# Moving the norm of the differential branch and the output gate of a state-space stage into its chunk steps

### What is the reference?

```python
    df_o = diff_attention(dq, dk_all, dv_all, lam)
    df_out = (rmsnorm(df_o, lp['df_subln']) * (1.0 - lam_init)).reshape(b, L, DF_HEADS * DF_V)

    h0 = ctx['ssm'] if latent else jnp.zeros((b, 2, SSM_HEADS, SSM_P, SSM_N), h.dtype)
    ssm_out, ssm_state = ssd_mixer(s_x, s_z, s_b, s_c, s_dt, h0, lp)
...
    # in ssd_mixer:
    xbc = jax.nn.silu(depthwise_conv(jnp.concatenate([s_x, s_b, s_c], axis=-1), lp['ssm_conv_w'], lp['ssm_conv_b']))
...
    y = y_f + rev(y_b) + lp['ssm_d'][:, None] * x4
    y = rmsnorm(y.reshape(b, L, SSM_HEADS * SSM_P) * jax.nn.silu(s_z), lp['ssm_norm'])
```

### What does the change do?

On ScalarE the square root of the differential norm moves behind the conv's tanh and the logarithm; the second gate tanh and the fourth weight split move behind the token copies. On VectorE the scaling of the mean square moves behind the convolution; the reciprocal and multiply, done in two pieces of 640 columns in the opening, are done in four pieces of 320 columns at the ends of chunk steps 3 to 6; the output gate moves to the end of step 7; two weight splits stand later by a few instructions.

```diff
--- before.py
+++ after.py
@@ -1258,19 +1258,19 @@
             gates.split_hi(act, 0)
             gates.split_hi(act, 1)
             act.activation(dsq, df, ACT.Square).then_inc(df_sq_ready, 1)
-            act.wait_ge(df_ms_ready, 1)
-            act.activation(drstd, drstd, ACT.Sqrt).then_inc(df_root_ready, 1)
             act.wait_ge(conv_ready, 1)
             act.activation(th[:], xc[:], ACT.Tanh, scale=0.5).then_inc(conv_tanh, 1)
             gates.tanh(act, 0)
             gates.split_hi(act, 2)
-            gates.tanh(act, 1)
-            gates.split_hi(act, 3)
             act.wait_ge(dt_one, 1)
             act.activation(dtl[:], dte[:], ACT.Ln).then_inc(dt_ln, 1)
+            act.wait_ge(df_ms_ready, 1)
+            act.activation(drstd, drstd, ACT.Sqrt).then_inc(df_root_ready, 1)
             for t in range(NT):
                 act.wait_ge(tok_turned, t + 1)
                 act.activation(xtok[:, t, :], ps[:, tok_bank(t), 0:384], ACT.Copy).then_inc(tok_copied, 1)
+            gates.tanh(act, 1)
+            gates.split_hi(act, 3)
 
             def repeat(s):
 
@@ -1410,11 +1410,6 @@
             for c in range(4):
                 if c in (1, 2):
                     gates.split_lo(v, c - 1)
-                if c == 3:
-                    v.wait_ge(df_sums_done, 1)
-                    v.tensor_scalar(drstd[:, :, 0:SAMPLE], ps[:, 4:7:2, :], 1.0 / 64, EPS, ALU.mult, ALU.add)
-                    v.tensor_scalar(drstd[:, :, SAMPLE:T], ps[:, 5, 0:2 * PROMPT].rearrange("p (a b) -> p a b", a=2), 1.0 / 64, EPS,
-                                    ALU.mult, ALU.add).then_inc(df_ms_ready, 1)
                 w = [vec[:, V_CW + 4 * tap + c:V_CW + 4 * tap + c + 1] for tap in range(3)]
                 link(v.tensor_scalar(xc[:, c], sx[:, c, 0:CW], w[0], vec[:, V_CB + c:V_CB + c + 1], ALU.mult, ALU.add))
                 link(v.scalar_tensor_tensor(out=xc[:, c], in0=sx[:, c, 1:1 + CW], scalar=w[1], in1=xc[:, c], op0=ALU.mult, op1=ALU.add))
@@ -1425,36 +1420,42 @@
                     chain.mark(ins)
             v.wait_ge(dt_exp, 1)
             v.tensor_scalar(dte[:], dte[:], 1.0, None, ALU.add).then_inc(dt_one, 1)
-            def scale_df(c):
-                link(v.reciprocal(drstd[:, c], drstd[:, c]))
-                chain.mark(v.scalar_tensor_tensor(out=df[:, c], in0=df[:, c], scalar=sub[:, 0:1], in1=drstd[:, c],
+            v.wait_ge(df_sums_done, 1)
+            v.tensor_scalar(drstd[:, :, 0:SAMPLE], ps[:, 4:7:2, :], 1.0 / 64, EPS, ALU.mult, ALU.add)
+            v.tensor_scalar(drstd[:, :, SAMPLE:T], ps[:, 5, 0:2 * PROMPT].rearrange("p (a b) -> p a b", a=2), 1.0 / 64, EPS,
+                            ALU.mult, ALU.add).then_inc(df_ms_ready, 1)
+
+            def scale_df(c, half):
+                a = slice(half * (T // 2), (half + 1) * (T // 2))
+                v.wait_ge(df_root_ready, 1)
+                link(v.reciprocal(drstd[:, c, a], drstd[:, c, a]))
+                chain.mark(v.scalar_tensor_tensor(out=df[:, c, a], in0=df[:, c, a], scalar=sub[:, 0:1], in1=drstd[:, c, a],
                                                   op0=ALU.mult, op1=ALU.mult))
 
-            v.wait_ge(df_root_ready, 1)
+            def gate_z():
+                v.wait_ge(z_tanh, 1)
+                link(v.tensor_scalar(thz, thz, 0.5, 0.5, ALU.mult, ALU.add))
+                link(v.tensor_tensor(sz[:], sz[:], thz, ALU.mult))
+
             link(v.tensor_scalar(sub[:], vec[:, V_SUB:V_SUB + 1], vec[:, V_LI + 1:V_LI + 2], None, ALU.mult))
-            scale_df(0)
             v.wait_ge(conv_tanh, 1)
 
             link(v.tensor_scalar(th[:], th[:], 0.5, 0.5, ALU.mult, ALU.add))
             v.tensor_tensor(xc[:], xc[:], th[:], ALU.mult).then_inc(conv_silu, 1)
-            gates.split_lo(v, 2)
-            gates.split_lo(v, 3)
             v.wait_ge(dt_ln, 1)
             link(v.scalar_tensor_tensor(out=dt[:], in0=dtu[:], scalar=0.0, in1=dtl[:], op0=ALU.max, op1=ALU.add))
             v.scalar_tensor_tensor(out=a8[:], in0=dt[:], scalar=-1.0, in1=ea[:].unsqueeze(1).broadcast_to([P, NT, 8]),
                                    op0=ALU.mult, op1=ALU.mult).then_inc(a_ready, 1)
-            v.wait_ge(z_tanh, 1)
-            link(v.tensor_scalar(thz, thz, 0.5, 0.5, ALU.mult, ALU.add))
-            link(v.tensor_tensor(sz[:], sz[:], thz, ALU.mult))
+            gates.split_lo(v, 2)
             v.wait_ge(conv_silu, 1)
             for c in range(2):
                 for t0, t1, src in ((0, SAMPLE, 0), (SAMPLE, T, SAMPLE + 2)):
                     chain.mark(v.tensor_scalar(y[:, c, t0:t1], xc[:, c, src:src + t1 - t0],
                                                vec[:, V_SD + c:V_SD + c + 1], None, ALU.mult))
+            gates.split_lo(v, 3)
             v.wait_ge(cum_done, 1)
             cum = ps[:, 2, 0:40].rearrange("p (d a b) -> p a d b", d=2, a=NT)
             chain.mark(v.tensor_scalar(nac[:].rearrange("p a (d b) -> p a d b", d=2), cum, -1.0, None, ALU.mult))
-            scale_df(1)
             for t in range(NT):
                 v.wait_ge(bc_done, t + 1)
                 for dr, tri in ((0, C_LE), (1, C_GE)):
@@ -1523,6 +1524,10 @@
                         gates.split_lo(v, j + 2)
                 if s >= 2:
                     update(s - 2)
+                if 3 <= s < 7:
+                    scale_df(*divmod(s - 3, 2))
+                if s == 7:
+                    gate_z()
             v.wait_ge(y_added, 2 * NS)
             v.tensor_tensor(y, y, sz[:], ALU.mult).then_inc(gated_ready, 1)
             v.wait_ge(ysum_done, 1)
```

### What did one profiled run look like?

One profiled execution on the slowest core, in us unless ns is written; L12 is line 12 of the kernel. 1 busy time (PEld: TensorE's weight loads), 2 busy tenths in 40 slices (PEclk: granted clock), 3 DMA queues, 4 the chain that ended last, 5 costly groups with the idle time before them and its releaser, 6 DMA issues. The chain is left out here.

```text
span 2987.6 us, 44986 instructions
## 1 busy us (share of the span) xinstructions
PE 2748.5 (92%) x18016; PEld 2173.5 (73%) x18016; DVE 1982.2 (66%) x2649; ACT 1453.5 (49%) x1708; POOL 433.4 (15%) x164
## 2 busy tenths in 40 slices
PE   6998999697798999999999899996978899999997
PEld 5996778596786666666689777886967766666664
DVE  3216556756737988999752374666656489988897
ACT  3214444432225777777541144443322367777773
POOL 1000000010012333433010000000100223333320
PEclk9999999898998999999999999998989799999998
DMA  8202112134948999999742111121277399999994
GB/s 314 71 29 90 54 55 66 48 92 165 384 153 296 376 390 386 386 392 383 278 158 72 54 52 56 58 63 55 85 263 259 141 333 388 383 389 386 387 390 146
DMA packets 374814, 636.67 MB, mean 213 GB/s; under 512 B 12800, under 2 KB 124416, under 8 KB 373632
## 3 DMA queue, kind: packets, MB, share of 16 engines
q1 hardware_dynamic: 368704, 614.13, 56.7%
q0 software_dynamic: 5952, 20.32, 2.8%
HBM read 588.80 MB, written 50.86 MB: 214 GB/s over the span
## 5 line engine op out<-in xcount | busy, mean ns | idle before, releaser
L2379 DVE TENSOR_TENSOR w_lo<-expert_raw,w_hi 128x2048 fp32r<-128x2048 f32 x382 | 863.8, 2287 | 72.0 <-ACT w_hi L2318 71.5
L2318 ACT ACTIVATE w_hi<-expert_raw 128x2048 fp32r<-128x2048 f32 x384 | 736.3, 1918 | 285.9 <-PE ps L2211 271.4
L2209 PE MATMUL ps<-w_hi,xe_hi 128*80 128x512 f32 x1024 | 407.9, 398 | 0.0
L2210 PE MATMUL ps<-w_lo,xe_hi 128*80 128x512 f32 x1024 | 404.0, 395 | 0.0
L2211 PE MATMUL ps<-w_hi,xe_lo 128*80 128x512 f32 x1024 | 401.0, 392 | 0.0
L2170 POOL DMA_INDIRECT h<-tok_rows,rows x32 | 271.5, 8484 | 217.9 <-DMA sum_rows<-h,rows 182.0
L1663 PE MATMUL ps<-branch_mix_hi,merge_w_hi 128*128 128x320 f32 x512 | 167.7, 328 | 52.0 <-DVE merge_w_lo L1777 44.9
L2211 PEld LDWEIGHTS ps<-w_hi,xe_lo 128*80 128x80 f32 x1024 | 152.4, 149 | 86.3 <-issue 1.6
L872 PE MATMUL ps<-h_hi,attention_gate_w_hi 128*128 128x320 f32 x640 | 207.0, 323 | 6.2 <-DVE attention_gate_w_lo L859 6.2
L2209 PEld LDWEIGHTS ps<-w_hi,xe_hi 128*80 128x80 f32 x1024 | 152.4, 149 | 80.2 <-issue 1.4
L2210 PEld LDWEIGHTS ps<-w_lo,xe_hi 128*80 128x80 f32 x1024 | 152.6, 149 | 77.4 <-issue 1.2
(11 more groups left out here) (353 smaller groups left out, 5410.0 us busy)
## 6 DMA issues: line engine op xcount, KB each, us to landing
expert_raw<-in_exp_w_gate SPq DMA_DIRECT2D x64, 2048.0 KB, 11.1
expert_raw<-in_exp_w_up SPq DMA_DIRECT2D x64, 2048.0 KB, 10.7
expert_raw<-in_exp_w_down SPq DMA_DIRECT2D x64, 2048.0 KB, 11.5
mod_raw<-in_mod_w SPq DMA_DIRECT2D x18, 2048.0 KB, 12.5
in_raw<-in_w_mix SPq DMA_DIRECT2D x20, 1024.0 KB, 5.8
attention_gate_raw<-in_w_in SPq DMA_DIRECT2D x80, 256.0 KB, 3.5
gate_tanh_back<-gate_rows SPq DMA_DIRECT2D x64, 320.0 KB, 8.2
gate_rows<-cq SPq DMA_DIRECT2D x40, 320.0 KB, 2.3
```

The source lines that it names most:

```text
L2209: pe.matmul(ps[0:SLOTS, bank, :], hi[:, k, :], whi[:, s, w, :], start=(k == 0), stop=False)
L2210: pe.matmul(ps[0:SLOTS, bank, :], hi[:, k, :], wlo[:, s, w, :], start=False, stop=False)
L2318: act.activation(whi[:, (2 * i + kh) % SPLIT], raw[:, i % RAW, KH * kh:KH * kh + KH], ACT.Copy).then_inc(hi_ready, 1)
L2379: v.tensor_tensor(wlo[:, s], raw[:, i % RAW, KH * kh:KH * kh + KH], whi[:, s].bitcast(F32), ALU.subtract).then_inc(lo_ready, 1)
```

### What were the times without the change?

| what | value |
|---|---|
| time, median of 3 runs | 2990.41 us (2988.62 to 2992.1) |
| time of the profiled execution | 2989.46 us |
| span of its trace | 2987.6 us |
| TensorE busy | 2748.5 us (92%) |
| VectorE busy | 1982.2 us (66%) |
| ScalarE busy | 1453.5 us (49%) |
| GpSimd busy | 433.4 us (15%) |
| `ssm` of layer 0, first VectorE instruction to the last | 553.23 to 716.26 us |
| `ssm` opening, layer 0, to the first `exp_cum` | 553.23 to 598.57 us |

### Did it help?

Change in run time: -0.59%.

The changed kernel takes 2973.12 us (median of 5 runs, 2969.31 to 2974.57) against 2990.41 us before (again the median of 5 runs, 2988.62 to 2992.1); the ratio is 0.9941, with a 95% interval of 0.9928 to 0.9954. It is faster by 17.3 us. The span of its trace is 2971.3 us (before: 2987.6).

What follows compares the result with a forecast made beforehand. VectorE and the gate matmuls waiting for each other bound the opening, TensorE the chunk steps. 8.8 us gained less 0.5 us given back, over two layers, made 16.6 us, so 2973.8 us; predicted 2974 us, range 2967 to 2982.

Steps and rivals of the forecast that it cites:

- Masked products 8.8 us earlier per layer: End of the opening: the masked B-C products were to start near 583.5 us in place of 592.32.
- the start of the third gate half: Opening: the second gate tanh behind the token copies, with one more table load, holds this half back to about 579 us.
- They don't add up: Opening: the times of the parts moved out don't simply sum; walking the waiting line gives 8.8 us per layer.
- the wait with the scaling: Opening, ahead of the last convolution piece: 4.3 us between pieces leave; the scaling of 1.5 us returns behind the convolution.
- the first and the second pair: Opening, VectorE: reciprocal with multiply, first about 5.0 us, second 4.98 us directly ahead of the masked products, both moved out.
- the z gate: Opening, VectorE: the output gate's 2.3 us per layer, moved out to the chunk steps.
- ScalarE's extra work ahead of the token copies: Opening: the root now stands ahead of the token copies, a table load of 1.28 us and 1.27 us.
- 0.5 us per layer given back in the steps: Chunk steps: pieces of about 2.5 us delay the next step's first weight split; 0.1 us allowed in each of five steps.
- The case with GpSimd: Chunk steps: TensorE, needing the first split near 642.7 us, loses some where GpSimd's product runs beside that split.
- The way to a slower kernel: Chunk steps: every piece delays TensorE by its full 2.5 us, 25 us over both layers, ending at 2998.8 us; slower 0.03.

### Why was the prediction right?

The forecast was 2974 us (range 2967 to 2982), a gain of 16.6 us; measured were 2973.1 us.

**The main cause.** The kernel became 17.3 us faster because the wait for the sums of squares and two reciprocal-and-multiply pairs of 5.0 us each no longer stand in the line in which VectorE, ScalarE and TensorE wait for each other in the stage's opening. The line ends at the masked B-C products ("masked products" below), VectorE's first work for the chunk steps. With the second pair alone put back directly ahead of them, the kernel took 2985.6 us, 12.5 us more than the changed one (2973.1); the other 4.8 us belong to the rest of the change together. With both pairs kept whole in the opening, but placed where VectorE idles for 4.5 us twice, it took 2973.3 us: it was their place, not their being in the opening.

The place needs the new order around it. With the pieces moved alone, and ScalarE's order, the scaling of the mean square and the weight splits as before, it took 2981.2 us, 9.2 us less than before and 8.1 us more than with the new order. The two shares of 12.5 and 8.1 us overlap, since taking the pairs out brings its full amount only with the new order. The traces show where the 8.1 us arise. VectorE no longer waits for the sums in the middle of the convolution, and ScalarE's conv tanh starts 12.96 us into the stage in place of 17.42 (17.50 with the pieces moved alone):

```profile
570.65 2.34 ACT L1264 ACTIVATE conv_tanh<-conv 128x2568 f32<-128x2568 f32 x1
```

```profile
563.79 2.34 ACT L1262 ACTIVATE conv_tanh<-conv 128x2568 f32<-128x2568 f32 x1 [6.57 <-DVE conv L1416]
```

The first row is of the kernel before, whose stage starts at 553.23 us, the second of the changed kernel, whose stage starts at 550.83. Of these 4.5 us, 4.0 reach the masked products of layer 0: they start 32.05 us into the stage, and at 36.01 us with the pieces moved alone. How much of it the single parts bring (the scaling and the square root moved back, the second gate tanh behind the token copies, the later weight splits), and what the first pair is worth alone, stays open: they were not tried one by one.

**Masked products 8.8 us earlier per layer: forecast too high, the term that was mis-sized.** They start 7.0 us (layer 0) and 7.4 us (layer 1) earlier. The forecast put the start of the third gate half, TensorE's last large block of matmuls ahead of them, near 579 us; it started at 579.1 us (576.74, plus the 2.40 us by which the stage began earlier). From there to the masked products the forecast left 4.5 us. Before the change the half took 3.6 us (583.06 to 586.67), and the rest takes 1.0 us, so it had the half at the full clock. It took 5.2 us, from 576.74 to 581.90. TensorE had idled 2.33 us just ahead of it, for the gate tanh with its table load, and was granted 0.53 of its clock from 577.23 to 580.63 us, near the lower of its two levels (1.2 of 2.4 GHz).

**What follows them: not in the sum, and about as large.** The forecast took the time from the masked products to the first chunk step as unchanged. It became 1.5 us shorter in layer 0 and 1.0 us in layer 1. TensorE no longer idles 5.29 us for the reciprocal ahead of it, and the granted clock there is 1.00 in place of 0.50 in layer 0 and 0.83 in place of 0.50 in layer 1. With the second pair put back alone, the idle time of 5.29 us, the low clock (0.52) and the old length of 7.0 us were all back. So at the first step the kernel is 8.6 and 8.4 us ahead, where the forecast had 8.8. The first step of layer 0 became another 1.1 us shorter (its granted clock is 1.00 in place of 0.94), that of layer 1 did not change. The Trainium skill, "TensorE: Matmul & The Clock Gate", section "What's actually happening", says that the throttled state is the default and that activity releases it; the rows of this case agree (0.50 behind 5.29 us of idle time, 1.00 in layer 0 where that idle time is gone).

**"They don't add up": right.** The four terms that leave the opening of one layer are the wait with the scaling (4.3 us), the first and the second pair (5.0 and 4.98 us) and the z gate (2.3 us), 16.6 us in all, and the stage gained 9.1 and 7.4 us. The z gate's 2.3 us were worth nothing: put back into the opening they cost 0.4 us by the medians, less than the spread of the runs, and nothing in the stage. Taking the first pair away made the SiLU 2.4 us earlier, and without the new order on ScalarE the token copies still stood behind the logarithm and started no earlier.

**ScalarE's extra work ahead of the token copies: right, and cheap.** The prediction counted a table load and the square root (1.28 and 1.27 us) ahead of the copies. ScalarE's timeline in the changed kernel:

```profile
566.35 0.62 ACT L855 ACTIVATE ssm_gate_w_hi<-ssm_gate_raw 128x512 fp32r<-128x512 f32 x1
567.00 1.28 ACT L1266 ACT_TABLE_LOAD   x1
568.29 0.24 ACT L1266 ACTIVATE dt_l<-dt_e 128x40 f32<-128x40 f32 x1
568.54 1.28 ACT L1268 ACT_TABLE_LOAD   x1
569.84 1.27 ACT L1268 ACTIVATE x<-x 128x1280 f32<-128x1280 f32 x1
572.19 0.87 ACT L1271 ACTIVATE conv_tok<-ps 128x384 f32<-128x384 f32 x2 [1.09 <-PE ps L1342]
```

Logarithm, root and their two table loads are through at 571.1 us, and ScalarE then waits 1.09 us for TensorE (0.93 us in layer 1): the root costs nothing where it stands now. The Trainium skill, "ScalarE: Activation LUTs", section "What ACT_TABLE_LOAD costs", gives 1283 ns for a table load and adds a drain of about 1380 ns to each switch. The first agrees with the 1.28 us here. The second does not show: each load starts at once behind the instruction ahead of it and the next function starts 1.29 or 1.30 us after the load's start. The measurement decides; the sum went by the trace's 1.28 us.

**0.5 us per layer given back in the steps: right in kind, too low in layer 1.** It is 0.50 us in layer 0 and 0.92 us in layer 1. The forecast had each piece delay the first weight split of the next step, which would then hold by a few tenths or lose some beside GpSimd's product. By its own numbers there was no margin: a split from 642.0 us that takes 0.69 ends at 642.7, just when it is needed. So it came out in layer 0: in one step the split ends at 640.38 us, the matmul that waits for it starts at 640.44, and each of the four half pieces costs 0.1 us. The z gate, the fifth piece, costs nothing that shows. The case with GpSimd came in layer 1, once: the split took 1.10 us beside GpSimd's products, and TensorE lost 0.5 us there. With both pairs whole in the opening and no half piece in the steps, the loss is gone (90.90 us for the later steps against 91.04 us before the change, 91.86 against 91.86 in layer 1).

**The sum.** Forecast: 16.6 us, 2974 us. Measured: 16.58 us in the two stages, 2973.1 us in all. The mechanism and the order of size are earned; the match to a few tenths is luck. The lower clock in the third gate half took 1.6 us from one term of layer 0, the clock behind the masked products gave 1.5 us to a part that the sum did not have, and the first step gave 1.1 us that nobody had forecast. Per layer the forecast was 8.3 us, and the stages gained 9.1 and 7.4. The way to a slower kernel, in which each piece delays TensorE by its full 2.5 us, did not come about: the delay is 0.1 us, and 0.5 us once. (Its 2998.8 us also counts the 1.0 us given back in the steps twice; 25 us less the gain of 17.6 us makes 2997.8.)

### What carries over to other kernels?

Before work is moved to a later stage, look for idle stretches of the same engine close by: here 10 us of VectorE's work per layer fitted two waits of 4.5 us a few instructions away, delayed what follows by only 0.5 to 0.7 us, and brought the same gain as four half pieces in four steps. An instruction on a waiting line can cost more than its length when it leaves TensorE idle: the pair of 5.0 us cost 6.3 us here, and behind its 5.29 us of idle time the granted clock was 0.52 in place of 1.00. And when a wait is taken away ahead of one engine, ask what the next one in the line then waits for; 8.1 of these 17.3 us came only when the order on ScalarE and VectorE was changed as well.

### What had not been expected

- An instruction taken away can slow the matmuls behind it. With the pieces moved alone, the third gate half ran at a granted clock of 0.59 (21 matmuls in 4.20 us) in place of 1.00 (33 matmuls). An idle stretch of 2.32 us now lay in the transposes ahead of it, where 0.71 us had lain before. In the changed kernel too the clock was low (0.53) behind an idle stretch of 2.33 us. That the stretch is the cause was not tested by a run of its own.
- GpSimd and VectorE slow each other, and which instruction pays depends on where they meet. (GpSimd's lengths in a profile are rough.) GpSimd's two products in a step take 1.43 us where they run beside VectorE's weighted inputs and mixing, and 1.89 us where a half piece has shifted VectorE so that they run beside the differences and the split. VectorE's weighted inputs take 0.84 us beside them and 0.42 us alone. In one step of layer 1 VectorE's split paid, 1.10 us in place of 0.69, and GpSimd's products took 1.35 us. GpSimd's timelines, before and changed:

```profile
641.30 1.43 POOL L1324 TENSOR_TENSOR c_scaled<-exp_cum,conv 64x256 f32<-64x256 f32 x2 [8.11 <-ACT dec L1306]
```

```profile
629.37 1.89 POOL L1324 TENSOR_TENSOR c_scaled<-exp_cum,conv 64x256 f32<-64x256 f32 x2 [8.11 <-PE ps L1385]
```
